# A pooling window by a running scan, and one tile of lookahead in the latent projection

## What was changed

It has two parts. In the pooling unit of the groups with windows 4, 8 and 16, one `tensor_tensor_scan` replaces the two, three or four shifted adds: its running value takes in the new token and gives off the token `w` places back. For this the input tile has 16 more columns in front, set to zero once by GpSimd, and the eviction writes behind them. The group with window 2 keeps its one add. In the second part `cq_b` of tile `pt+1` is added ahead of the rest of iteration `pt`, where before `cq_b` of tile `pt` stood at the head of its own iteration.

```diff
--- before.py
+++ after.py
@@ -305,7 +305,9 @@
         xt = [sb("xt%d" % i, (128, D), F32) for i in range(4)]
         sq = sb("sq", (128, D), BF16)
         xs = [sb("xs%d" % i, (128, D), BF16) for i in range(3)]
-        pin = [sb("pin%d" % i, (128, 512), F32) for i in range(4)]
+        pin = [sb("pin%d" % i, (128, 16 + 512), F32) for i in range(4)]
+        for i in range(4):
+            add("pool", lambda e, i=i: e.memset(pin[i][:, 0:16], 0.0), writes=["pin%d" % i])
         sgp = [sb("sgp%d" % i, (128, 496), F32) for i in range(4)]
         ta = [sb("ta%d" % i, (128, 512), F32) for i in range(2)]
         tb = [sb("tb%d" % i, (128, 512), F32) for i in range(2)]
@@ -388,7 +390,7 @@
                 add("pe", lambda e, c=c: e.matmul(banks[bi][:, 0:n_in], lhsT=w1p[:, c, 128 * g:128 * (g + 1)],
                                                   rhs=xnT[:, c, i0:i0 + n_in], start=(c == 0), stop=(c == 7)),
                     reads=xk + w1p_keys, writes=["bank%d" % bi], sig=(c == 7))
-            add("act", lambda e: e.activation(out=pin[s4][:, 0:n_in], in_=banks[bi][:, 0:n_in], func=AF.Copy),
+            add("act", lambda e: e.activation(out=pin[s4][:, 16:16 + n_in], in_=banks[bi][:, 0:n_in], func=AF.Copy),
                 reads=["bank%d" % bi], writes=["pin%d" % s4])
             for c in range(8):
                 add("pe", lambda e, c=c: e.matmul(banks[bj][:, 0:n_out], lhsT=w1p[:, c, 512 + 128 * g:512 + 128 * (g + 1)],
@@ -396,23 +398,19 @@
                     reads=xk + w1p_keys, writes=["bank%d" % bj], sig=(c == 7))
             add("act", lambda e: e.activation(out=sgp[s4][:, 0:n_out], in_=banks[bj][:, 0:n_out], func=AF.Silu),
                 reads=["bank%d" % bj], writes=["sgp%d" % s4])
-            cur = pin[s4][:, :]
-            curk = "pin%d" % s4
-            lo = 0
-            for k in range(g + 1):
-                sh = 1 << k
-                dst_t = (ta, tb)[k % 2][s2]
-                dkey = ("ta%d", "tb%d")[k % 2] % s2
-                lo2 = lo + sh
-                add("dve", lambda e, dst_t=dst_t, cur=cur, lo2=lo2, sh=sh: e.tensor_tensor(
-                    out=dst_t[:, lo2:n_in], in0=cur[:, lo2:n_in], in1=cur[:, lo2 - sh:n_in - sh], op=ALU.add),
-                    reads=[curk], writes=[dkey])
-                cur, curk, lo = dst_t[:, :], dkey, lo2
             w = WIN[g]
-            add("dve", lambda e, cur=cur: e.scalar_tensor_tensor(
-                out=pld[s4][:, 0:n_out], in0=cur[:, 16:n_in], scalar=1.0 / w, in1=pin[s4][:, 16:n_in],
+            xin = pin[s4][:, 16:16 + n_in]
+            if g == 0:
+                add("dve", lambda e: e.tensor_tensor(out=ta[s2][:, 1:n_in], in0=xin[:, 1:n_in], in1=xin[:, 0:n_in - 1], op=ALU.add),
+                    reads=["pin%d" % s4], writes=["ta%d" % s2])
+            else:
+                add("dve", lambda e: e.tensor_tensor_scan(out=ta[s2][:, 0:n_in], data0=xin, data1=pin[s4][:, 16 - w:16 - w + n_in],
+                                                          initial=0.0, op0=ALU.add, op1=ALU.subtract),
+                    reads=["pin%d" % s4], writes=["ta%d" % s2])
+            add("dve", lambda e: e.scalar_tensor_tensor(
+                out=pld[s4][:, 0:n_out], in0=ta[s2][:, 16:n_in], scalar=1.0 / w, in1=xin[:, 16:n_in],
                 op0=ALU.mult, op1=ALU.subtract),
-                reads=[curk, "pin%d" % s4], writes=["pld%d" % s4])
+                reads=["ta%d" % s2, "pin%d" % s4], writes=["pld%d" % s4])
 
             def part_b():
                 add("pe", lambda e: e.matmul(banks[bk][:, 0:n_out], lhsT=wp[:, g, :], rhs=pld[s4][:, 0:n_out],
@@ -607,8 +605,10 @@
             add("act", lambda e: e.activation(out=Vaug[:, m, :, 128:129], in_=Vaug[:, m, :, 128:129], func=AF.Copy,
                                               scale=0.0, bias=1.0), writes=["Vaug_i%d" % m])
 
+        cq_b(0)
         for pt in range(npt):
-            cq_b(pt)
+            if pt + 1 < npt:
+                cq_b(pt + 1)
             if v_init[0] < NKB:
                 vaug_init()
             if pt + 2 < npt:
```

## The computation

```python
def pool_mixer(u, pool_w, pool_scale):            # u: (B, L, 512), four groups of 128 channels
    ...
    for g, w in zip(groups, POOL_WINDOWS):        # windows 2, 4, 8, 16
        c = jnp.cumsum(g, axis=1)
        c_prev = jnp.pad(c, ((0, 0), (w, 0), (0, 0)))[:, :L]
        mean = (c - c_prev) / jnp.minimum(count_max, float(w))
        outs.append(mean - g)
    ...
    mixed = jnp.einsum("blgc,gcd->blgd", pooled, pool_w)
    return mixed.reshape(B, L, D_POOL) * pool_scale

def hybrid_layer(h, ...):
    u = rmsnorm(h, norm_g) @ w_in
    pool_in, pool_gate, c_q, c_kv, k_r, attn_gate = jnp.split(u, SPLIT_POINTS, axis=-1)
    pool_out = jax.nn.silu(pool_gate) * pool_mixer(pool_in, pool_w, pool_scale)
    q  = (rmsnorm(c_q, q_norm_g) @ w_q_b).reshape(...)     # c_q has 256 columns
    kv = (rmsnorm(c_kv, kv_norm_g) @ w_kv_b).reshape(...)  # c_kv has 128 columns
    ...
    attn = mla_attention(q_nope, q_rope, k_nope, k_rope, v, chunk_id)
    attn_out = jax.nn.silu(attn_gate) * attn
    mix = jnp.concatenate([pool_out, attn_out], axis=-1) @ w_out
    return h + mix                                # then a final rmsnorm
```

## Baseline

| | before |
|---|---|
| time, median of 2 runs | 449.42 us (448.69 to 450.15) |
| the profiled execution's own time | 448.46 us |
| its span on the slowest core (8 cores: 439.5 to 446.7) | 446.7 us |
| PE busy | 357.6 us (80%) |
| DVE busy | 217.5 us (49%) |
| ACT busy | 216.0 us (48%) |
| POOL busy | 65.9 us (15%) |
| PE busy in 110 to 190 us of the span | 66.4 of 80 us |

### Profiler output for the unedited kernel

How to read it: one execution, slowest core, us unless ns; L and a number is a source line. 1 busy time by engine, 2 the same in 40 slices (tenths; PEclk the granted TensorE clock), 3 DMA queues, 4 the chain that set the end, 5 groups by cost and what they waited for, 6 DMA issues and landing times. The chain is left out here.

```text
span 446.7 us, 7654 instructions; the slowest of 8 cores (439.5 to 446.7 us)
## 1 busy us (share of the span) xinstructions
PE 357.6 (80%) x2396; PEld 187.8 (42%) x2396; DVE 217.5 (49%) x443; ACT 216.0 (48%) x463; POOL 65.9 (15%) x139
## 2 busy tenths in 40 slices
PE   0354999999888698867758888889999889888792
PEld 0243655555444344322225544445454444444440
DVE  0362489998342414466642355555333441422644
ACT  4462577533545444565635533354444645546122
POOL 7341135200322121200010000000000000000011
PEclk9995799999999989999987999999999999999898
DMA  8999876800720000000023022222112211211234
GB/s 177 236 233 185 174 167 109 110 9 1 207 43 0 3 0 0 1 1 1 1 62 83 1 96 94 96 94 96 47 60 84 94 48 48 97 46 50 95 109 173
DMA packets 19190, 36.08 MB, mean 81 GB/s; under 512 B 9664, under 2 KB 11328, under 8 KB 18896
## 3 DMA queue, kind: packets, MB, share of 16 engines
q1 hardware_dynamic: 7952, 28.66, 19.3%
q0 software_dynamic: 11200, 6.95, 13.2%
HBM read 34.16 MB, written 8.39 MB: 95 GB/s over the span
## 5 line engine op out<-in xcount | busy, mean ns | idle before, releaser
L802 ACT ACTIVATE sb_pTb<-bank 128x512 bf16<-128x512 f32 (+4 forms) x160 | 84.0, 532 | 86.9 <-PE bank L799 66.4
L810 PE MATMUL bank<-sb_Vaug,sb_pTb 128*128 128x129 bf16 (+1 forms) x544 | 57.3, 220 | 18.6 <-ACT sb_pTb L802 17.8
L810 PEld LDWEIGHTS bank<-sb_Vaug,sb_pTb 128*128 128x128 bf16 (+1 forms) x544 | 35.4, 97 | 66.2 <-issue 61.8
L887 DVE TENSOR_TENSOR sb_yb<-bank,sb_xr 128x512 f32<-128x512 f32 x32 | 22.1, 691 | 74.2 <-PE bank L883 70.0
L796 PE MATMUL bank<-sb_qnT,sb_knT 128*128 128x512 bf16 (+4 forms) x160 | 56.7, 354 | 0.0
L388 PE MATMUL bank<-sb_xnT,sb_w1p 128*128 128x512 bf16 (+2 forms) x160 | 34.8, 366 | 12.3 <-DMA sb_w1p<-w_in 11.5
L264 POOL TENSOR_SCALAR sb_stat<-sb_stat 128x1 f32<-128x1 f32 (+1 forms) x33 | 8.7, 264 | 239.9 <-DVE sb_ob L897 175.7
L883 PE MATMUL bank<-sb_wo,sb_poT 128*128 128x512 bf16 x128 | 33.7, 387 | 1.0 <-DVE sb_aoT L874 1.0
L394 PE MATMUL bank<-sb_xnT,sb_w1p 128*128 128x496 bf16 (+2 forms) x160 | 33.3, 357 | 0.0
L883 PE MATMUL bank<-sb_wo,sb_aoT 128*128 128x512 bf16 x128 | 33.1, 381 | 0.0
L431 PE MATMUL bank<-sb_w,sb_xnT 128*128 128x512 bf16 x128 | 30.7, 387 | 0.9 <-ACT sb_sga L434 0.9
(11 more groups left out here) (106 smaller groups left out, 558.6 us busy)
## 6 DMA issues: line engine op xcount, KB each, us to landing
sb_xt<-x SPq DMA_DIRECT2D x16, 512.0 KB, 8.1
sb_xr<-x SPq DMA_DIRECT2D x16, 512.0 KB, 3.7
out<-sb_ob SPq DMA_DIRECT2D x16, 512.0 KB, 2.9
sb_w1p<-w_in POOLq DMA_DIRECT2D x8, 256.0 KB, 21.8
sb_wo<-w_out POOLq DMA_DIRECT2D x8, 256.0 KB, 5.4
sb_w<-w_in POOLq DMA_DIRECT2D x8, 240.0 KB, 13.4
sb_cosT<-cos_t SPq DMA_DIRECT2D x1, 1032.0 KB, 5.2
sb_sinT<-sin_t SPq DMA_DIRECT2D x1, 1032.0 KB, 10.5
```

The lines of the kernel that those rows point to most:

```text
L802: add("act", lambda e: e.activation(out=pTb[pi][0:Mk, 0:N], in_=banks[sb_i][0:Mk, 0:N], func=AF.Exp, scale=SCALE), reads=["bank%d" % sb_i] ...
L810: add("pe", lambda e, j=j, jj=jj: e.matmul(o_ap(oset, jj, 0, 129), lhsT=pTb[pi][0:Mk, 128 * (j - ja):128 * (j - ja) + 128], rhs=Vaug[0:Mk, ...
L887: add("dve", lambda e, hf=hf, ob_i=ob_i: e.tensor_tensor(out=yb[s][:, 512 * hf:512 * hf + 512], in0=banks[ob_i][:, 0:512], in1=xr[s][:, 51 ...
```

## Timing with the edit

New time over old: 0.9672, so faster.

| | before | after |
|---|---|---|
| time, median | 448.44 us (10 runs, 446.91 to 450.40) | 433.89 us (11 runs, 432.42 to 435.51) |
| ratio to before | | 0.9672, 95% interval 0.9651 to 0.9693 |
| spans of the eight cores | 439.5 to 446.7 us | 426.1 to 430.9 us |
| block 2, by core: first projection matmul to first matmul of block 3 | 78.1 to 79.3 us | 65.0 to 65.1 us |

The account below looks back on a forecast made before the run. The prediction took TensorE as the limit, stopping once per tile in block 2 and nearly always busy in block 1's measured stretch. Its sum was 449.4 - 11.4 + 1.3 - 0.5 + 0.3 = 439.1 us, range 436 to 444.

Parts of the forecast that it names:

- the mechanism: Block 2: squares of tile pt+1 go ahead of the eviction of tile pt, breaking the cycle; nearly all 11.4 us go.
- the main term: Block 2: TensorE's 11.4 us of waiting for the scaled tile before its transposes, taken off the time.
- the starting value: Whole kernel: the time before the change, 449.4 us, from which the sum starts.
- the price of a stop: Block 2: TensorE's stops, one per tile, counted at their idle time before the transposes, 11.4 us in all.
- The ends: Block 2, first and last tiles: nothing to look ahead to, so 1 to 1.5 us of waiting stay; 1.3 us in the sum.
- The lead: Block 2: with the lookahead the scaled tile has a whole iteration, some 4 us, to spare.
- the 0.5 us forecast for it: Block 1: relief of VectorE gains perhaps 0.5 us where the last pooling results end the block.
- price for a scan: Block 1: no row gives it; at one add, 0.68 us, VectorE saves about 4 us; at three, 2.05 us, it breaks even.
- The sum's 0.3 us for the memsets: Start of the kernel: four small memsets cost GpSimd a few tenths, 0.3 us added.
- The way to a slower kernel: Block 1: scans waiting at each element, 5.5 us each, lengthen it about 28 us, to about 467 us; slower by over 2%: 0.05.

## Looking back

### Why the prediction was wrong

The forecast was 439.1 us, a gain of 10.3 us; the kernel took 433.89 us against 448.44, a gain of 14.55 us, below the forecast range of 436 to 444. The direction and the mechanism (a lookahead that opens the ring in block 2) were right, and the main term was too small. Of the 5.2 us between forecast and measured time, 1.0 us is the starting value: 449.4 us from two runs, 448.44 us from ten.

**The main cause.** The gain comes from the lookahead in block 2. With the lookahead alone, the shifted adds kept, the kernel took 434.49 us (ratio 0.9698, 0.9654 to 0.9742); with the scan alone 449.0 us (1.0012, 0.9988 to 1.0036). Before, each tile went round a ring: TensorE's transposes, their eviction by ScalarE, ScalarE's squares of the next tile, GpSimd's root, VectorE's scaling, the next transposes. ScalarE works through its list in order, so the squares, whose input had been there since an iteration earlier, stood behind an eviction. With the lookahead the idle time before the transposes fell from 11.4 to 0.4 us, and block 2 from 78.1 to 79.3 us, by core, to 65.0 to 65.1 us. Behind block 2 nothing moved: from the first matmul of block 3 to the end the cores took 253.6 us on the mean before and after. Block 2 also began 1.3 us earlier on the mean, but that start differed by as much (1.4 us) between two kernels with the same block 1.

**The step that failed: the price of a stop.** The forecast took TensorE's idle time before the transposes, 11.4 us, for all that the stops cost, and kept 1.3 us of it. Without the stops block 2 became 13.0 to 14.3 us shorter. Three things were left out or mis-sized.

- *Overlap, about 2.0 us.* Matmuls overlap when they follow without a gap: eight projection matmuls of 0.33 us each took 1.46 us together. The idle time doesn't show what is lost of this at a stop. A plain tile, one whose fill is an attention gate, took 4.10 us before, with 0.75 us of idle time, so 3.35 us of work; after, the same work takes 3.19 us. Each stop cost 0.16 us beside its idle time. The first and the last transposes of block 2, on a core without a lower clock before (core 1) and on core 2 after, give the same:

```profile
117.08 0.33 PE L565 MATMUL bank<-sb_ident,sb_cn 128*128 128x128 bf16 x3 [0.43 <-DVE sb_cn L554]
187.59 0.23 PE L565 MATMUL bank<-sb_ident,sb_cn 16*128 16x16 bf16 x3
...
118.87 0.33 PE L563 MATMUL bank<-sb_ident,sb_cn 128*128 128x128 bf16 x3 [0.43 <-DVE sb_cn L552]
175.96 0.23 PE L563 MATMUL bank<-sb_ident,sb_cn 16*128 16x16 bf16 x3
```

The stretch was 70.51 us and, after, 57.09 us: 13.42 us less, of which the idle time of the twelve stops in it is 11.43 us and the rest, 1.99 us, is twelve times 0.166 us. The profile records when a matmul starts and models when it ends, so the 13.42 us are measured and their split rests on modelled ends. The Trainium skill, page "TensorE: Matmul & The Clock Gate", section "Step-by-step: what each phase is for", says that a matmul's drain is hidden behind the next one's fill only when matmuls follow each other; the trace agrees, with 0.16 us per stop.
- *Clock, about 1 us, on five of eight cores, in the profiled execution with the slowest among them.* One tile, the ninth, has no fill unit behind its projection; it stopped TensorE for 2.47 us. On core 6 of the kernel before the timeline and the clock by stretch (third figure from the end) read:

```profile
154.97 0.33 PE L565 MATMUL bank<-sb_ident,sb_cn 128*128 128x128 bf16 x3 [2.47 <-DVE sb_cn L554]
155.13 2.37 PE L527 MATMUL bank<-sb_w,sb_xnT 128*128 128x384 bf16 x8
157.29 2.71 PE L431 MATMUL bank<-sb_w,sb_xnT 128*128 128x512 bf16 x8
159.84 0.33 PE L565 MATMUL bank<-sb_ident,sb_cn 128*128 128x128 bf16 x3
...
154.00:156.00 2.00, 1.03 (x7) 0.64 (x8) 0.71 (x2) 0.61 (x2) 0.00 (x0) 0.88 0.00 0
156.00:158.00 2.00, 2.00 (x7) 0.91 (x6) 0.03 (x1) 1.14 (x6) 0.88 (x2) 0.50 0.00 0
```

The granted clock was 0.50 of full speed from 156 to 158 us, 1.2 instead of 2.4 GHz. The two groups behind the stop took 2.37 and 2.71 us; elsewhere they take 1.46 and 1.89. That is 1.7 us, of which the next stop (0.7 us) took part back, since the tile then arrived in time. Block 2 took 79.0 to 79.3 us on the five cores with the dip and 78.1 us on the three without. With the fill dealt out so that the ninth tile has one, and nothing else changed, the dip there went; but the stop came back at the end of block 2 with 2.49 us, the clock fell there, and the kernel took 448.08 us. With the change no core shows a lower clock from 115 to 170 us. Two of the eight show it at the start of block 3, behind stops of 0.84 to 1.62 us close together, where the kernel before shows none though it stops there for 0.90 to 1.37 us; this took 1.0 to 1.4 us back on the two, neither of them the slowest core. On core 1:

```profile
178.00:180.00 2.00, 1.02 (x4) 0.24 (x3) 1.48 (x8) 1.68 (x5) 0.00 (x0) 0.50 0.01 4
```

- *The ends, 0.9 us.* The forecast kept 1 to 1.5 us of waiting at the first and last tiles; 0.4 us stayed.

For a core with the dip: 11.0 us of idle time + eleven stops at 0.166, 1.8 us, + 1.7 us of slow matmuls = 14.5 us, against 14.1 us measured in block 2; some 0.3 us went back at the border to block 3, where TensorE's wait grew from 1.2 to 1.5 us. It grew as much with the scan alone and not with the lookahead alone; why is open.

**The lead.** The forecast said that the scaled tile would have a whole iteration, some 4 us, to spare. In a plain tile it has about 2 us, which is enough. That the lead matters and not only the open ring was shown by putting the squares behind the gate's SiLU on ScalarE, still ahead of the eviction: the kernel took 439.96 us, TensorE waited 0.69 us in every other plain tile, and 5.8 of the 14.0 to 14.6 us were lost again (439.96 - 434.2, the mean of 433.89 with the whole change and 434.49 with the lookahead alone).

**The scan.** That relief of VectorE in block 1 would be worth little was right; the 0.5 us forecast for it can't be seen, as the kernel with the scan alone took 449.0 us against 448.4. TensorE was busy 39.85 of 40 us there before and 39.78 after. The forecast had no price for a scan and bounded it by one to three adds: it took 1.22 us at 512 elements, 1.8 adds of 0.68 us. VectorE's 9.6 us of saved work bought no time that can be seen. The sum's 0.3 us for the memsets was near their own time on GpSimd, 0.46 us for the four; that they lengthen the kernel is not shown. The way to a slower kernel, a scan as long as eight adds, didn't come.

**What stays open.** Which stops put the clock down is not settled: of the kernel before's eight cores three went through the same 2.47 us stop at full clock, and the changed kernel shows the dip on two cores without a stop of that length.

### What to carry to other kernels

When engines hand a tile round in a ring, look in each engine's list for an operation whose input is long there but which stands behind the last step of the tile before; moving it one tile ahead takes the ring's latency off the path, and it must start early enough to cover its whole chain. Price a stop of TensorE by the distance from one tile to the next before and with no stop, not by the idle time: here 11.0 us of idle time were worth 13 to 14 us. Work taken off an engine that is nearly as busy as the limiting one was worth nothing that could be measured while the limiting one was full.

### What the runs showed of the hardware

- A scan costs twice as much per element as an add. From 256 to 512 elements it went from 0.689 to 1.220 us, 2.07 ns per element; the add went from 0.419 us (255) to 0.687 us (511), 1.05 ns. The Trainium skill, page "DVE: opcode table, instruction layouts, handler registers and perf-mode slots", section "6. Datapath and trigger behaviour", says that the built-in scan feeds a result back to an earlier stage and runs at half throughput; the trace agrees.
- The granted clock fell to half (0.50, that is 1.2 instead of 2.4 GHz) behind single stops of 2.4 to 2.5 us, but not on every core: on five of eight cores in the kernel before and with the scan alone, on three directly behind the stop that the dealt-out fill had moved, and on four with the squares put behind the gate's SiLU, where block 2 took 72.6 instead of 70.9 us. No stop of 1.3 us or less within block 2 was followed by it. At the border to block 3, stops of 0.84 to 1.62 us close together were, on two cores with the whole change and on one with the lookahead alone.
